# Weighted sums of gathered rows: two 128x128 products a slot replaced by four 64x64 products on quarters of the array

## What was changed

The 128 tokens and the 1024 columns are each cut in half. A slot now has four products, one for each pair of row half r and column half h; each takes 64 partitions of the diagonal and of the gathered rows and writes 64 partitions of PSUM, so that the four use four different quarters of the array. Bank r holds row half r, and column half h of it lies on the partitions 64*((r+h)%2) and up. The diagonal is stored as 128x64 (two 64x64 diagonals under each other), made from a folded identity `ident2`. Whoever reads the sum out of PSUM does it in four copies of 64x512 in place of one of 128x1024, once a tile.

```diff
--- before.py
+++ after.py
@@ -1081,6 +1081,9 @@
 ROUTE_FROM, ROUTE_STEP, ROUTE_LONG = 4, 30.5, 52.5
 PROJECT_AT, DELTA_AT, ATTEND_AT, ROUTE_AT = 115, 221, 334, 477
 EVERY = ((PROJECT_AT, DELTA_AT, 4, (0, 1, 2)), (DELTA_AT, ATTEND_AT, 4, (0,)), (ATTEND_AT, NSLOT * FRONT, 3, (0,)))
+
+
+QUARTERS = [(r, h, slice(64 * r, 64 * r + 64), slice(64 * ((r + h) % 2), 64 * ((r + h) % 2) + 64)) for h in range(2) for r in range(2)]
 
 
 class Between:
@@ -1990,7 +1993,7 @@
         self.g, self.d = g, d
         self.steps = [(t, 0, SLOTS[t]) for t in range(NTILES)] + [(None, 0, 0)]
         self.r = g["route"]
-        names = "h2_psum taken scaled x2 square mean root rstd yn yw fold1 folded dotted gelu coef diag v_used summed x1e_in fin_in g2_in packed"
+        names = "ident2 h2_psum taken scaled x2 square mean root rstd yn yw fold1 folded dotted gelu coef diag v_used summed x1e_in fin_in g2_in packed"
         self.f = {n: m.sem("e_" + n) for n in names.split()}
         self.h2_in = [m.sem("e_h2_in0"), m.sem("e_h2_in1")]
         self.y_out = m.sem("e_y_out")
@@ -2130,8 +2133,10 @@
             if not on_dve(c):
                 at = self.on_pe(c) - 1
                 act.wait_ge(f["coef"], c + 1)
+                if at == 0:
+                    act.wait_ge(f["ident2"], 1)
                 some(act, f["v_used"], at - DIAGS + 1)
-                act.activation(g["diag"][:, at % DIAGS, :], g["ident"][:, :], ACT.Copy, scale=g["coef"][:, of]).then_inc(f["diag"], 1)
+                act.activation(g["diag"][:, at % DIAGS, :], g["ident2"][:, :], ACT.Copy, scale=g["coef"][:, of]).then_inc(f["diag"], 1)
 
         def slot(n):
             if n == 0 and in_psum(t):
@@ -2153,7 +2158,9 @@
             if not group(fi):
                 yield 0.9
                 act.wait_ge(f["v_used"], self.on_pe(number(fi, SLOTS[fi] - 1)))
-                act.activation(g["yacc"][:, :], SK[:, 0:D], ACT.Copy).then_inc(f["taken"], 1)
+                for r, h, tokens, out in QUARTERS:
+                    last = act.activation(g["yacc"][tokens, h * 512:(h + 1) * 512], g["PS"][out, r, :], ACT.Copy)
+                last.then_inc(f["taken"], 1)
             yield 8
             act.wait_ge(f["x2"], fi + 1)
             act.activation(g["yacc"][:, :], g["ye"][:, :], ACT.Square, accum_out=g["sse"][:, :]).then_inc(f["square"], 1)
@@ -2182,13 +2189,13 @@
             pe.wait_ge(self.uv_in[c % RING], 16 * (c // RING + 1))
             if n == 0:
                 some(pe, f["taken"], t)
-            for h in range(2):
-                last = pe.matmul(PS[:, h, :], g["diag"][:, (at - 1) % DIAGS, :], g["uvbuf"][:, c % RING, D + h * 512:D + (h + 1) * 512],
+            for r, h, tokens, out in QUARTERS:
+                last = pe.matmul(PS[out, r, :], g["diag"][tokens, (at - 1) % DIAGS, :], g["uvbuf"][tokens, c % RING, D + h * 512:D + (h + 1) * 512],
                                  start=(n == 0), stop=(n == SLOTS[t] - 1 and not rows))
             if n == SLOTS[t] - 1 and rows:
                 pe.wait_ge(f["summed"], self.on_dve(c))
-                for h in range(2):
-                    last = pe.matmul(PS[:, h, :], g["ident"][:, :], g["yacc"][:, h * 512:(h + 1) * 512], start=False, stop=True)
+                for r, h, tokens, out in QUARTERS:
+                    last = pe.matmul(PS[out, r, :], g["ident2"][tokens, :], g["yacc"][tokens, h * 512:(h + 1) * 512], start=False, stop=True)
             last.then_inc(f["v_used"], 1)
 
         return weighted, None, []
@@ -2237,7 +2244,9 @@
             if group(fi):
                 some(dve, f["square"], fi)
                 dve.wait_ge(f["v_used"], self.on_pe(end))
-                dve.tensor_copy(g["h2e"][:, fi % 2, :], SK[:, 0:D]).then_inc(f["fold1"], 1)
+                for r, h, tokens, out in QUARTERS:
+                    last = dve.tensor_copy(g["h2e"][tokens, fi % 2, h * 512:(h + 1) * 512], PS[out, r, :])
+                last.then_inc(f["fold1"], 1)
                 dve.wait_ge(f["folded"], 1)
                 dve.tensor_tensor(acc, SK[:, 2 * 512:4 * 512], g["g2"][:, :], ALU.mult).then_inc(f["scaled"], 1)
             else:
@@ -2262,6 +2271,7 @@
 
     def folding(self, dve):
         f, g = self.f, self.g
+        dve.tensor_tensor(g["ident2"][:, :], g["ident"][:, 0:64], g["ident"][:, 64:P], ALU.add).then_inc(f["ident2"], 1)
         dve.tensor_reduce(g["fold_s"][:, :], g["ident"][:, :].rearrange("p (r c) -> p c r", r=4), AX.X, ALU.add).then_inc(f["fold1"], 1)
         dve.wait_ge(f["fold1"], 1)
         dve.tensor_copy(g["fold"][:, :].rearrange("p (r c) -> p r c", r=4), bc(g["fold_s"][:, :].unsqueeze(1), [P, 4, LS])).then_inc(f["fold1"], 1)
@@ -3292,7 +3302,7 @@
             attend_first(nc, g, d, FRONT)
         for name, shape in (("uvbuf", [P, RING, 2 * D]), ("h2e", [P, 2, D]), ("fnorm", [P, D]), ("ye", [P, D]), ("yacc", [P, D]),
                             ("g2", [P, D]), ("sse", [P, 1]), ("dots", [P, NSLOT]),
-                            ("diag", [P, DIAGS, P]), ("gate_s", [P, NSLOT // 4]), ("fold", [P, P])):
+                            ("diag", [P, DIAGS, 64]), ("ident2", [P, 64]), ("gate_s", [P, NSLOT // 4]), ("fold", [P, P])):
             g[name] = m.sb(name, shape)
         g["acts"] = g["coef"] = g["dots"]
         g["fold_s"] = g["gate_s"]
```

## The computation

```python
u = jnp.take(u_tab, eidx, axis=0)
act = jax.nn.gelu(jnp.einsum('thkd,td->thk', u, xb).astype(F32), approximate=False)
coef = (gate * act).astype(xb.dtype)
vv = jnp.take(v_tab, eidx, axis=0)
return jnp.einsum('thk,thkd->td', coef, vv)
```

## Where the time went without the edit

| | before |
|---|---|
| median of 3 runs | 3990.01 us (3989.75 to 3995.74) |
| profiled execution, its own time | 4006.66 us |
| profiled execution, span | 4005.0 us |
| busy: PE / PEld / DVE / ACT / POOL | 80% / 43% / 61% / 39% / 30% |
| mean granted TensorE clock | 0.922 |
| L2186, the weighted sums on PE | 3620 instructions, 1776.1 us busy |
| L2134, the diagonals on ACT | 905 instructions, 402 ns each |
| the chain that ended last | PE 34%, DMA 27%, DVE 10%, ACT 5% |
| of that, L2186 / the gathers | 17% / 22% |
| HBM traffic | 326 GB/s over the span |

### One profiled run, no edit

How to read it: one execution, slowest core, us unless ns; L and a number is a source line. 1 busy time by engine, 2 the same in 40 slices (tenths; PEclk the granted TensorE clock), 3 DMA queues, 4 the chain that set the end, 5 groups by cost and what they waited for, 6 DMA issues and landing times.

```text
span 4005.0 us, 37508 instructions
## 1 busy us (share of the span) xinstructions
PE 3212.6 (80%) x11175; PEld 1706.5 (43%) x11175; DVE 2462.1 (61%) x5379; ACT 1550.9 (39%) x4388; POOL 1196.6 (30%) x1160
## 2 busy tenths in 40 slices
PE   7989687599879887985687777698789779879876
PEld 2437444355456434662344344254245235225322
DVE  0336345388879557885677565756756755755664
ACT  1223241243337324543465443343343343343333
POOL 0013000233433223333332232333333333433342
PEclk9999799799989898998798888899999999999999
DMA  9232332898999889888976789799999999999997
GB/s 348 105 140 104 137 127 76 356 365 331 374 361 386 309 341 365 284 292 343 376 295 264 283 312 381 303 407 409 421 411 411 421 410 420 404 422 413 408 385 318
DMA packets 235073, 1303.39 MB, mean 325 GB/s; under 512 B 25861, under 2 KB 30237, under 8 KB 98682
## 3 DMA queue, kind: packets, MB, share of 16 engines
q0 software_dynamic: 156016, 1120.64, 70.3%
q1 hardware_dynamic: 75146, 170.27, 11.4%
q10 hardware_dynamic: 3712, 10.09, 0.7%
HBM read 1270.18 MB, written 35.05 MB: 326 GB/s over the span
## 4 chain that ended last, share of the span: by engine, by line
PE 34%; DMA 27%; DVE 10%; ACT 5%; issue 4%; SPq 1%; POOL 1%; DVEq 0%; ACTq 0%; POOLq 0%
DMA uvbuf<-in_peer_uv,idx 22%; PE PS L2186 17%; DVE uvbuf L2223 4%; PE PS L1812 4%; PE PS L2540 3%; PE PS L1487 2%; DMA uvbuf<-in_peer_uv,idx_s 2%; DMA wq<-in_peer_wq 1%; PE PS L2537 1%; DVE yacc L2209 1%; PE PS L1459 1%; DMA ckeys<-rest_scratch 1%; PE PS L1798 1%; ACT dots L2129 1%; PE PS L1430 1%
## 5 line engine op out<-in xcount | busy, mean ns | idle before, releaser
L2186 PE MATMUL PS<-uvbuf,diag 128*128 128x512 f32 x3620 | 1776.1, 625 | 330.0 <-ACT diag L2134 312.1
L2056 POOL DMA_INDIRECT uvbuf<-in_peer_uv,idx x1024 | 1090.9, 1065 | 2060.7 <-PE PS L2186 1812.8
L2186 PEld LDWEIGHTS PS<-uvbuf,diag 128*128 128x128 f32 x3620 | 666.3, 199 | 1192.7 <-ACT diag L2134 598.6
L2223 DVE SCALAR_TENSOR_TENSOR uvbuf<-uvbuf,PS 128x1024 f32<-128x1024 f32 x544 | 664.3, 1221 | 543.0 <-DMA uvbuf<-in_peer_uv,idx 485.5
L2223 DVE SCALAR_TENSOR_TENSOR uvbuf<-uvbuf,h2e 128x1024 f32<-128x1024 f32 x512 | 621.8, 1221 | 319.4 <-DMA uvbuf<-in_peer_uv,idx 318.1
L2127 ACT ACTIVATE dots<-dots 128x1 f32<-128x1 f32 x1056 | 213.4, 202 | 1473.3 <-DVE uvbuf L2223 1470.7
L2134 ACT ACTIVATE diag<-ident,dots 128x128 f32<-128x128 f32 x905 | 363.4, 402 | 83.9 <-PE PS L2186 55.6
L1812 PEld LDWEIGHTS PS<-h2T,wq 128*128 128x128 f32 x2304 | 292.7, 194 | 110.5 <-issue 97.8
L2129 ACT ACTIVATE dots<-dots,gate 128x1 f32<-128x1 f32 x1024 | 301.3, 294 | 33.3
L1812 PE MATMUL PS<-h2T,wq 128*128 128x128 f32 x2304 | 296.8, 277 | 15.5 <-ACT qhT L1757 7.4
L483 PE MATMUL PS<-w_in_sb,hT 128*128 128x512 f32 (+1 forms) x512 | 203.1, 556 | 3.7 <-DVE hT L508 2.7
(11 more groups left out here) (445 smaller groups left out, 3227.1 us busy)
## 6 DMA issues: line engine op xcount, KB each, us to landing
wq<-in_peer_wq SPq DMA_DIRECT2D x12, 2048.0 KB, 34.5
uvbuf<-in_peer_uv,idx POOLq DMA_INDIRECT x1024, 10.4
w_in_sb<-in_w_in SPq DMA_DIRECT2D x7, 2048.0 KB, 18.1
wst<-in_w_in SPq DMA_DIRECT2D x7, 2048.0 KB, 24.8
wada<-in_w_ada SPq DMA_DIRECT2D x5, 2048.0 KB, 15.4
wq<-in_w_ada SPq DMA_DIRECT2D x5, 2048.0 KB, 10.7
sh<-pre_scratch SPq DMA_DIRECT2D x12, 768.0 KB, 5.8
wout<-in_w_out SPq DMA_DIRECT2D x2, 4096.0 KB, 22.7
```

What stands on the lines that cost most here:

```text
L2056: pool.indirect_dma_start(out=g["uvbuf"][:, c % RING, :], out_offset=None, in_=d["peer_uv"], in_offset=bass.IndirectOffsetOnAxis(ap=at, ax ...
L2186: last = pe.matmul(PS[:, h, :], g["diag"][:, (at - 1) % DIAGS, :], g["uvbuf"][:, c % RING, D + h * 512:D + (h + 1) * 512], start=(n == 0), ...
L2223: dve.scalar_tensor_tensor(g["uvbuf"][:, c % RING, 0:D], g["uvbuf"][:, c % RING, 0:D], 1.0, h2, ALU.mult, ALU.mult, accum_out=g["dots"][:, ...
```

## On the chip

The edit saved 1.3% of the run time.

| | before | after |
|---|---|---|
| median | 3992.88 us (3989.75 to 3996.3, 4 runs) | 3946.07 us (3937.71 to 3953.32, 4 runs) |
| ratio | | 0.9872, 95% interval 0.9849 to 0.9895 |
| span of the profiled execution | 4005.0 us | 3936.0 us |
| mean granted TensorE clock in it | 0.922 | 0.802 |

The kernel became faster: the medians lie 47 us apart, 1.2%, and the ratio says 1.3%, with an interval that holds both.

A forecast was written before the change was run, and what follows sets the result against it. It took TensorE, full late at 2.61 us a slot, and the gathers, also full late, to bound the stream of slots. Gains of 85 us in the middle and some 15 late made 3990 less 100, 3890 us, range 3810 to 4010.

The forecast's parts named there:

- All four quarters run at once: In the slots' sums on TensorE: row halves overlap, less than fully; if column halves do too, 0.5 us less a slot.
- two column halves which share rows don't overlap: In the sums: a slot takes 2.12 us, 0.4 more, the kernel ends at about 4180 us; chance of slower 0.26.
- A slot takes 1.1 to 1.3 us: A slot's sums on TensorE take 1.1 to 1.3 us instead of 1.72, if column halves overlap as well.
- 450 us less of PE's time: Over 905 slots of sums, 0.5 us less each saves 450 us of PE time, little of it on the path.
- Late, nothing to gain but the 1.5% between 416 and 422 GB/s, 15 us: Late, with gathers full at DMA share 1.01, 1200 us can shrink by 1.5%, some 15 us.
- TensorE is full there as well: Late, sums of 1.72 us and router products of 0.89 us fill TensorE without a gap, 2.61 us a slot.
- In the middle, 215 us less on PE give 85: From 800 to 2700 us, about 430 slots save some 215 us of PE; DVE and DMA waits leave 85 us gained.
- The copies out of PSUM in four pieces and the smaller diagonals, a few us either way: At the end of a tile four copies, and per slot smaller diagonals: worth a few us either way.

## Afterwards

### Why the prediction was wrong

The direction was right and 3946 us lies in the range of 3810 to 4010, but the forecast was 100 us of gain and 47 came.

The main cause of the small outcome is that most of what PE was spared turned into waiting for other engines and the gathers. In the first 512 slots PE's busy time fell by 200 us and 144 of them became idle time of PE; in the last 543 it fell by 183 us and the gathers, with DMA at 1.01, allowed 12 us. The step that failed is the price of PE's time in the first part: 85 us for 215.

- *All four quarters run at once; the rival was that two column halves which share rows don't overlap.* Right: at full clock a slot takes 1.01 us and not 2.12, in two steps of four instructions that start within 20 ns. The Trainium skill, TensorE: Matmul & The Clock Gate, section Measured speedup vs the span model, gives each further tile about 4 ns; here two starts in a step lie mostly 6 or 7 ns apart, and 3 ns at 743.61 us. When the column halves were made to share their quarters again, with all else of the change kept, the kernel took 4074.4 us, 76 above the one before.
- *A slot takes 1.1 to 1.3 us, because two attention products of 64 rows overlapped less than fully in their 1.06 us.* The size was nearly right, the reason not. Those 1.06 us are now read as two full steps of 0.43 and 0.2 of passage, though no run took them apart: products on parts of the array and on the whole of it follow each other with a loss at each change. The 0.71 us that a slot of sums gains in front of the router's products (1.72 to 1.01) are reduced by 0.2 us in these full-size products behind it (16 instructions in 1.99 us instead of about 1.78). With a tiny product a slot on a quarter the old kernel took 4110.4 us, with the same on the full array 4056.3.
- *450 us less of PE's time.* 383 came in the two parts, 200 in the first 512 slots and 183 behind them, and that this is near is partly luck. Over the whole program the sums lost 516 us, more than forecast, and all other products took 131 us more (1437 to 1568). Two things that the prediction didn't have stand behind the 131: the passages (374 of them at 0.2 us are 75 us) and the clock, which fell from 0.92 to 0.80 in the mean (some 44 us: from start to start, 188 us of these products ran at half clock in the first 512 slots against 143 before, and 59 against 14 behind them; half of the difference is lost). Both are estimates. The clock makes the sums longer as well: at half clock a slot takes 1.76 us, and in the last 543 slots 504 of 790 us of the sums ran at half clock, against 31 of 1021 before. PE's idle time had grown, from 370 us to 514 in the first 512 slots and from 245 to 417 in the rest.
- *Late, nothing to gain but the 1.5% between 416 and 422 GB/s, 15 us.* Right: 12 us in the traces. With 15 of 16 columns of the sums left out as well, the 543 last slots took 1394 us against 1398: the gathers set 2.55 us a slot. That TensorE is full there as well, as the prediction had it from the rows at 3000 us, doesn't hold for the part as a whole: before, it was busy 1164 of 1410 us.
- *In the middle, 215 us less on PE give 85.* This is the term that failed. PE lost 200 us in the first 512 slots, about as forecast, but the stretch lost 57 in the traces, or an estimated 35 to 40 if the traces' 69 us are scaled to the 47 of the medians. The 0.4 us of gain per us of PE's time (85 of 215) was too much: the traces show 0.28, and it fades further on. The chain that ended last shows why: 198 us of the sums left it in this part, but gathers, dot products and others took 141 us of that again. The 100 us that I forecast are what the kernel gains when nearly all of the sums' columns are left out: 0.9753 of the time before, 97 us by the medians of those runs.
- *The copies out of PSUM in four pieces and the smaller diagonals, a few us either way.* No run took them apart.

That PE's time has less and less of a price is seen over all kernels tried, sorted by PE's busy time in the first part (all in us):

| kernel | PE busy, slots 0 to 512 | length of that part | PE busy, slots 512 to 1055 | length of that part |
|---|---|---|---|---|
| changed, sums with 32 of 512 columns | 1029 | 1755.5 | 455 | 1394.3 |
| changed kernel | 1274 | 1787.6 | 981 | 1397.7 |
| changed, zero products added | 1394 | 1824.8 | 974 | 1398.7 |
| before | 1474 | 1844.2 | 1164 | 1409.8 |
| changed, all sums on two quarters | 1520 | 1874.5 | 1200 | 1440.4 |
| before, tiny product a slot on the full array | 1543 | 1875.0 | 1276 | 1435.4 |
| before, tiny product a slot on a quarter | 1600 | 1894.9 | 1332 | 1465.7 |

The length follows PE's busy time with a slope that gets flatter: 0.40 from the last row to before, 0.28 from before to the changed kernel, 0.13 from there to hardly any sums. Each row is one profiled execution, and neighbours scatter about this: 0.66 from two quarters to before. Late it is flat below about 1000 us; of the two kernels around 1440 there, the one with less PE time is 5 us longer, so PE's busy time doesn't tell all. With nearly all of their columns left out the sums give only another 45 us by the medians (3901.3 us against 3946.1).

What the clock took back can only be estimated. Counted from start to start, in the first 512 slots 179 of 445 us of the sums and 188 of 829 us of other products ran at half clock, against 133 of 702 and 143 of 772 before. Taken at full clock throughout, the sums would be 267 + 179 / 2 = 356 us; with before's share at half clock (702 over 569 + 133 / 2, a factor of 1.10) 393 us, some 50 less than the 445. For the other products it is (188 - 143) / 2 = 22 us. Such a sum of 70 to 75 us is worth an estimated 10 to 20 us of the kernel, at 0.13 to 0.28 per us. Behind slot 512 the clock has hardly a price, as the gathers set the pace there. Adding zero products to the first 512 slots in order to lift the clock gave a kernel of 3990.0 us, so nothing was won by that; a clock held up at no cost in time was not tried, and its price stays open. Passages priced alike: the records hold 374 stretches of sums between other products; at 0.2 to 0.34 us each that is 75 to 127 us of PE's time, worth an estimated 10 to 35 us of the kernel.

### What to carry to other kernels

Before halving an engine's work, find what the kernel takes when that work is nearly gone; here it was 3901 us, so halving the sums could not be expected to give 100. Then price the work per stage by its slope: where a second resource runs at full (here the gathers at DMA share 1.00), it is next to nothing, 12 us for 183 us of PE. And products on quarters of TensorE's array should do better next to each other, as each stretch of them between full-size ones pays for two passages; no run here rearranged them.

### What the chip showed that I had not expected

- Four float32 products on the four quarters take as long as one product of 128x128 with the same columns: a slot in a row of slots takes 0.86 us at full clock, where one with two full-size products takes 1.72.
- A change between 64x64 and 128x128 products costs PE 0.1 to 0.17 us: two of them cost 0.2 us in one comparison (2.14 us a slot against 1.95) and 0.34 in another (1.86 and 1.09 us against 1.72 and 0.89). The loss shows on both sides of the 64x64 products.
- TensorE ran at half of its clock (1.2 of 2.4 GHz) for a larger part of the time in the kernels in which it waited more: in the last 543 slots the mean was 0.98 with PE busy 1164 of 1410 us, 0.73 with 981 of 1398, 0.56 with 455 of 1394. At half clock a slot of four quarter products takes 1.76 us, as long as the old slot at full clock.
- A product of 32 columns on the full array between long ones costs 0.2 us: a slot took 1.95 us with it and 1.72 without.
